# Differences and token sums of a seven-product feed-forward block, moved from GpSimd to VectorE

## The chip, the cores and the metric

The kernel runs on one core of a Trainium2 chip. The metric is the time of one execution on the device in microseconds (us), lower is better. TensorE multiplies, VectorE, ScalarE and GpSimd do elementwise work, and SyncE issues the loads of the weights. In the profile they stand as PE, DVE, ACT, POOL and SP.

## What is computed

Two small transformer stacks over 512 tokens of width 1024. The part that matters here is the feed-forward block (FFN) of the second stack, which runs four times:

```
D_FF = 2816

def swiglu(x, w_gu, w_down):
    g, u = jnp.split(x @ w_gu, 2, axis=-1)
    return (jax.nn.silu(g) * u) @ w_down

x = layer_norm_2(DN_ALPHA * x + 0.5 * swiglu(x, ffn_w_gu[layer, 0], ffn_w_down[layer, 0]), ...)
...
x = layer_norm_2(DN_ALPHA * x + 0.5 * swiglu(x, ffn_w_gu[layer, 1], ffn_w_down[layer, 1]), ...)
```

## The kernel before

All products are in float32 split into a high and a low part: ScalarE copies a weight block to its high part (`high`), VectorE subtracts to get the low part (`low`), and TensorE does three matmuls for each pair (`mm3`). The tokens stand transposed in XTH and XTL.

An FFN has 11 column units of 256 gate and 256 up columns. Unit 0 is done plainly (`first`, two panels of weights). Units 1 to 10 each take two panels of 1 MB, one of gate columns and one of up columns, into the two buffers RAW (raw0, raw1). A unit's 2 x 2 blocks (tokens in two halves, depth in two halves, b11 and b21 of gate, b12 and b22 of up) are multiplied by seven products instead of eight. Product n of unit u needs weight factor n: factors 0 and 1 are b11 and b21 as loaded, 5 is b22, and 2, 3, 4, 6 are differences. Difference 3 is b12 - b11 and is put over b11; difference 2 is b22 minus difference 3; difference 4 is b22 - b12, over b12; difference 6 is b21 minus difference 2. Products 2 to 5 use four sums of token blocks (sum 2, 1, 3, 4), made once per FFN and split into high and low parts too. Each product is 24 matmuls of 256 columns.

Before the change GpSimd makes sum 3 and then all differences of units 1 to 10 in `differences(l, i, s)`; differences 2 and 6 go to two blocks in the token area (DIFF2, DIFF4). VectorE makes sums 1, 2 and 4 in `token_sums()`.

Nothing sorts the work: each engine runs its queue in the order in which the program was written. Factor q (counted through all units, seven each) goes into one of five slots (`tiles["slots"][q % 5]`); ScalarE and VectorE prepare factor q + 5 at step q, so factors 0, 1, 2 of unit u + 1 come at steps 2, 3, 4 of unit u, and its factors 3 and 4 at steps 5 and 6.

ScalarE's steps of a unit: after products 0, 2, 3, 4 it copies a bank to a snapshot (L1752), after product 2 it also applies silu, after product 6 it applies silu to bank A; each step ends with the copy of factor q + 5 (`high`, L1712). The snapshot after product 0 waits for the hidden product of the unit before (L2312), and product 2 waits for that snapshot. VectorE's steps: after product 1 a sum (L2307), after product 5 a sum (L2310), the first hidden half (L2312) and a sum (L2315), after product 6 the second hidden half (L2318); each step ends with the low part of factor q + 5 (`low`, L2249).

SyncE loads the panels in order. The gate panel of unit u + 1 waits for factor 3 and difference 6 of unit u, its up panel for factor 5 of unit u:

```
sp.wait_ge(sem["factor_ready"], at("factor_ready", ((l, i), u, 5 if half else 3)))
if half == 0:
    sp.wait_ge(sem["differences"], at("differences", ((l, i), u, 6)))
```

Of the kernel before, what the change touches and what calls it, by code (L numbers as in the profile page):

```python
# [15 lines left out]
F32 = mybir.dt.float32  # L16
# [5 lines left out]
P = 128  # L22
# [42 lines left out]
class Counts:  # L65
# [40 lines left out]
    unit_done factor_high factor_ready sum_ready sum3_ready sum_high sum_split snapped gate_summed unit_gated unit_hidden differences  # L106
# [99 lines left out]
def build(nc, A, out, scratch, ctx, counts):  # L206
# [39 lines left out]
    def unit_tiles(l, i, sums, slot, spare, hidden):  # L246
# [10 lines left out]
        tiles["slot"] = at("unit_slot", [P, 2048], slot, F32R)  # L257
        tiles["hidden"] = [at(f"hidden{u}", [P, 2, SEQ], b) for u, b in enumerate(hidden)]
# [163 lines left out]
    def factor(f, q):  # L422
# [6 lines left out]
        src = (gate_raw[:, 0:1024], gate_raw[:, 1024:2048], DIFF2, gate_raw[:, 0:1024], up_raw[:, 0:1024],  # L429
# [9 lines left out]
    DIFF2, DIFF4 = (SPARE[i][:, 0:4, 256:512] for i in range(2))  # L439
# [993 lines left out]
    def _(act):  # L1433
# [258 lines left out]
        def ffn(l, i):  # L1692
# [44 lines left out]
            high(4)  # L1737
            for q in range(count):
# [142 lines left out]
    def _(dve):  # L1881
# [358 lines left out]
        def ffn(l, i, s):  # L2240
# [11 lines left out]
            def token_sums():  # L2252

                def x(high, k0, t0):
                    return (XTH if high else XTL)[:, k0:k0 + 4, t0:t0 + 256].bitcast(F32)

                def end(n, a, b, op):
                    dve.tensor_tensor(tiles["sum"][n][:], a, b, op).then_inc(sem["sum_ready"], step("sum_ready", (f, n)))  # L2260
                    dve.wait_ge(sem["sum_ready"], at("sum_ready", (f, n)))
# [497 lines left out]
```

## Time and profile before

| | us |
|---|---|
| median of 3 runs | 3047.17 |
| lowest and highest run | 3044.32, 3047.51 |
| the profiled execution | 3049.26 |
| its span on the core | 3047.5 |
| TensorE busy in the span | 2891.3 (95%) |
| VectorE busy | 1655.5 (54%) |
| ScalarE busy | 1265.2 (42%) |
| GpSimd busy | 585.4 (19%) |

The busy shares are averages over stages with different limits. The four FFNs' units run from about 1062 to 1310, 1624 to 1880, 2064 to 2310 and 2670 to 2920 us. A wait in the trace is put down to the instruction that came last.

### The profile page before, as it was taken

How to read it: one execution, taken by the hardware profiler on the slowest of the kernel's cores; microseconds unless marked ns; L12 is line 12 of the kernel's file. 1: busy time of each engine (PE TensorE's matmuls, PEld its weight loads, DVE VectorE, ACT ScalarE, POOL GpSimd, SP SyncE). 2: the span in 40 equal slices, each digit the busy share in tenths (PEclk: the TensorE clock that was granted, in tenths of full speed). 3: DMA queues.
4: the chain of work that ended last, by engine and by line, in shares of the span. 5: the costliest groups of instructions: out<-in, count | busy, mean ns of one | idle time of the engine just before them, and what ended most of it. 6: DMA issues, size and time to landing. Idle time of an engine off the chain costs nothing.

```text
span 3047.5 us, 43223 instructions
## 1 busy us (share of the span) xinstructions
PE 2891.3 (95%) x18236; PEld 2534.4 (83%) x18236; DVE 1655.5 (54%) x2087; ACT 1265.2 (42%) x2081; POOL 585.4 (19%) x325
## 2 busy tenths in 40 slices
PE   7999999999999979999998999997999999989998
PEld 6888887788888779888777998887998876889987
DVE  4364343333335786644668656247655458676653
ACT  3323234444444344432654444234444248444441
POOL 1000000020000054500004442024440011054410
PEclk9999999999999999999999999998999999989999
DMA  5323222222222213233221323351323330222331
GB/s 197 131 98 110 97 97 83 84 77 77 76 86 72 97 63 104 84 111 101 69 70 56 99 96 111 104 148 56 104 91 111 85 96 2 70 69 93 101 108 72
DMA packets 186258, 278.68 MB, mean 91 GB/s; under 512 B 29578, under 2 KB 127034, under 8 KB 185936
## 3 DMA queue, kind: packets, MB, share of 16 engines
q1 hardware_dynamic: 177024, 247.17, 25.1%
q0 software_dynamic: 9040, 28.73, 3.0%
q8 instruction: 145, 2.38, 0.3%
q14 instruction: 49, 0.40, 0.0%
HBM read 271.56 MB, written 4.25 MB: 91 GB/s over the span
## 4 chain that ended last, share of the span: by engine, by line
PE 64%; DVE 13%; DMA 7%; issue 6%; POOL 6%; ACT 3%; POOLq 0%; SPq 0%; DVEq 0%; ACTq 0%
PE bank L664 17%; PE bank L666 17%; PE bank L665 17%; DMA raw<-in_ffn_w_gu 6%; POOL raw L2555 3%; POOL xt_spare L2555 3%; DVE w_low L2249 2%; DVE w_high L2249 2%; PE bank L802 2%; PE bank L890 1%; PE bank L858 1%; DVE sum L2260 1%; PE bank L874 1%; PE bank L822 1%; PE bank L811 1%
## 5 line engine op out<-in xcount | busy, mean ns | idle before, releaser
L1894 DVE TENSOR_TENSOR w_low<-raw,w_high 128x2048 fp32r<-128x2048 f32 (+1 forms) x132 | 296.1, 2243 | 663.5 <-ACT w_high L1450 657.1
L1450 ACT ACTIVATE w_high<-raw 128x2048 fp32r<-128x2048 f32 (+1 forms) x132 | 247.2, 1874 | 529.4 <-PE bank L666 522.9
L664 PE MATMUL bank<-xt_high,w_high 128*128 128x512 f32 (+1 forms) x1128 | 407.8, 361 | 3.7 <-DVE w_high L2249 2.8
L666 PE MATMUL bank<-xt_high,w_low 128*128 128x512 f32 (+1 forms) x1128 | 402.6, 357 | 0.0
L665 PE MATMUL bank<-xt_low,w_high 128*128 128x512 f32 (+1 forms) x1128 | 399.2, 354 | 0.0
L2523 POOL TENSOR_TENSOR small<-small 128x1 f32<-128x1 f32 (+1 forms) x43 | 25.3, 588 | 1233.4 <-DVE small L1919 1195.0
L664 PE MATMUL bank<-w_high,hidden_high 128*128 128x512 f32 x640 | 249.3, 390 | 0.0
L666 PE MATMUL bank<-w_high,hidden_low 128*128 128x512 f32 x640 | 249.0, 389 | 0.0
L665 PE MATMUL bank<-w_low,hidden_high 128*128 128x512 f32 x640 | 249.0, 389 | 0.0
L664 PEld LDWEIGHTS bank<-xt_high,w_high 128*128 128x128 f32 x1128 | 213.3, 189 | 40.7 <-issue 12.5
L666 PEld LDWEIGHTS bank<-xt_high,w_low 128*128 128x128 f32 x1128 | 216.6, 192 | 31.2
L665 PEld LDWEIGHTS bank<-xt_low,w_high 128*128 128x128 f32 x1128 | 213.7, 189 | 27.1
L2555 POOL TENSOR_TENSOR raw<-raw,raw 128x1024 f32<-128x1024 f32 x40 | 114.9, 2872 | 441.5 <-DMA raw<-in_ffn_w_gu 430.0
L1752 ACT ACTIVATE snapshot<-bank 128x512 f32<-128x512 f32 x160 | 95.0, 594 | 200.6 <-DVE hidden L2312 103.8
L664 PE MATMUL bank<-sum_high,w_low 128*128 128x256 f32 x512 | 150.2, 293 | 26.5 <-ACT snapshot L1752 26.5
L664 PE MATMUL bank<-sum_high,w_high 128*128 128x256 f32 x512 | 148.6, 290 | 22.0 <-ACT snapshot L1752 20.0
L664 PE MATMUL bank<-xt_high,w_low 128*128 128x256 f32 x384 | 112.9, 294 | 57.0 <-ACT snapshot L1734 57.0
L666 PE MATMUL bank<-sum_high,w_low 128*128 128x256 f32 x512 | 148.9, 291 | 0.0
L665 PE MATMUL bank<-sum_low,w_low 128*128 128x256 f32 x512 | 148.9, 291 | 0.0
L665 PE MATMUL bank<-sum_low,w_high 128*128 128x256 f32 x512 | 147.2, 287 | 0.0
L666 PE MATMUL bank<-sum_high,w_high 128*128 128x256 f32 x512 | 147.0, 287 | 0.0
L665 PEld LDWEIGHTS bank<-w_low,hidden_high 128*128 128x128 f32 x640 | 120.2, 188 | 24.9
(439 smaller groups left out, 7681.2 us busy)
## 6 DMA issues: line engine op xcount, KB each, us to landing
raw<-in_ffn_w_gu SPq DMA_DIRECT2D x80, 1024.0 KB, 5.3
raw<-in_ffn_w_down SPq DMA_DIRECT2D x44, 1024.0 KB, 4.9
raw<-in_b_w_in SPq DMA_DIRECT2D x40, 1024.0 KB, 5.1
raw<-in_a_w_in SPq DMA_DIRECT2D x24, 1024.0 KB, 5.1
raw<-in_a_w_out SPq DMA_DIRECT2D x8, 1024.0 KB, 4.9
raw<-in_ffn_w_gu SPq DMA_DIRECT2D x16, 512.0 KB, 5.5
raw<-in_w_out SPq DMA_DIRECT2D x5, 1024.0 KB, 5.0
raw<-in_w_mem_kv SPq DMA_DIRECT2D x4, 1024.0 KB, 5.3
```

Source lines behind the costliest of these rows:

```text
L664: pe.matmul(o, lh, rh, start=start, stop=False, skip_group_check=True)
L665: pe.matmul(o, lh, rl, start=False, stop=False, skip_group_check=True)
L666: return pe.matmul(o, ll, rh, start=False, stop=stop, skip_group_check=True)
L802: ins = pe.matmul(ps[4 + m % 2][:, a:b], q, k, start=True, stop=True)
L811: ins = pe.transpose(ps[6][0:w, i * P:(i + 1) * P], SBs[m % 4][:, a:a + w], ident[:])
L822: ins = pe.matmul(ps[7][half:half + 64, x * P:x * P + P], v, PTs[m % 4][:, a:a + P], start=start, stop=stop)
L858: ins = pe.matmul(ps[n % 4][:, r["lo"]:r["hi"]], r["q"], r["k"], start=True, stop=r["more"] is None)
L1450: act.activation(homes[n][0][:, 0:w], RAW[n % 2][:, 0:w], ACT.Copy).then_inc(sem["w_high_ready"], step("w_high_ready", n))
L1752: act.activation(SNAP[to][:].rearrange("p a n -> p (a n)"), bank[:], ACT.Copy).then_inc(sem["snapped"], step("snapped", (f, u, n)))
L1894: dve.tensor_tensor(homes[n][1][:, 0:w], RAW[n % 2][:, 0:w], homes[n][0][:, 0:w].bitcast(F32), ALU.subtract).then_inc(sem["w_low_ready"], ...
L2249: dve.tensor_tensor(dst, src, high.bitcast(F32), ALU.subtract).then_inc(sem["factor_ready"], step("factor_ready", key))
L2555: pool.tensor_tensor(dst, a, b, ALU.subtract).then_inc(sem["differences"], step("differences", (f, u, n)))
```

## The change

GpSimd no longer works for the FFNs. VectorE makes sums 1 and 2 first, then the rest of the entry, sum 3 and sum 4 where their products come; it makes the differences in the order of the products, differences 3 and 2 of unit u + 1 in step 4 of unit u, difference 4 in step 6, and difference 6 in step 0 of unit u + 1 itself. Difference 2 has a block of its own (`tiles["difference"]`). ScalarE's entry is put in the same order. SyncE's waits are written as before. The diff's core, first the blocks, then ScalarE's queue, VectorE's and GpSimd's:

```
-    DIFF2, DIFF4 = (SPARE[i][:, 0:4, 256:512] for i in range(2))
+    DIFF4 = SPARE[0][:, 0:4, 256:512]
...
             prepare(ids["first", l, i][-1])
             high(0)
             high(1)
-            for n in SUM_ORDER:
-                if n == 3:
-                    act.wait_ge(sem["sum3_ready"], at("sum3_ready", f))
-                else:
-                    act.wait_ge(sem["sum_ready"], at("sum_ready", (f, n)))
...
+            sum_high(2)
             for j in range(2):
                 act.wait_ge(sem["product_done"], at("product_done", ("acc", ("first", l, i), j)))
                 act.activation(SNAP[j][:].rearrange("p a n -> p (a n)"), ps[j][:], ACT.Silu).then_inc(sem["gate_read"], step("gate_read", (f, j)))
+            high(2)
+            sum_high(1)
             high(3)
-            high(2)
-            high(4)
             for q in range(count):
...
+                if q == 0:
+                    sum_high(3)
+                    high(4)
+                if q == 1:
+                    sum_high(4)
                 if q + 5 < count:
                     high(q + 5)
...
+            def difference(u, n):
...
+                if n == 3:
+                    dve.wait_ge(sem[f"panel_loaded{up % 2}"], at(f"panel_loaded{up % 2}", up))
+                    dve.wait_ge(sem["factor_ready"], at("factor_ready", (f, u, 0)))
+                    ins = dve.tensor_tensor(b11, b12, b11, ALU.subtract)
+                if n == 2:
...
+                    ins = dve.tensor_tensor(t2, b22, b11, ALU.subtract)
+                if n == 4:
+                    ins = dve.tensor_tensor(b12, b22, b12, ALU.subtract)
+                if n == 6:
...
+                    ins = dve.tensor_tensor(DIFF4, deep(b21), tiles["difference"][:], ALU.subtract)
+                ins.then_inc(sem["differences"], step("differences", (f, u, n)))
+                dve.wait_ge(sem["differences"], at("differences", (f, u, n)))
...
+            token_sum(1)
+            token_sum(2)
             low(0)
             low(1)
-            token_sums()
...
+            difference(1, 3)
+            difference(1, 2)
+            sum_low(2)
             for j in range(2):
...
+            low(2)
+            sum_low(1)
             low(3)
-            low(2)
-            low(4)
+            token_sum(3)
+            difference(1, 4)
             for q in range(count):
...
+                if q == 0:
+                    sum_low(3)
+                    low(4)
+                    token_sum(4)
+                if q == 1:
+                    sum_low(4)
+                if n == 4 and u + 1 < UNITS:
+                    difference(u + 1, 3)
+                    difference(u + 1, 2)
+                if n == 6 and u + 1 < UNITS:
+                    difference(u + 1, 4)
                 if q + 5 < count:
                     low(q + 5)
+                if n == 0:
+                    if u == 1:
+                        dve.wait_ge(sem["product_done"], at("product_done", ("panel", ids["first", l, i][1])))
+                    difference(u, 6)
...
-        def differences(l, i, s):
...
-                put(3, b11, b12, b11)
...
-                put(2, DIFF2, b22, b11)
-                put(4, b12, b22, b12)
...
-                put(6, DIFF4, b21, DIFF2)
```

Three places of the engines' order. In these rows each tile's name ends in a number of its own; xt_spare0 and xt_spare1 hold differences 2 and 6 before, xt_spare0 and difference_00 hold 6 and 2 now; w_high0, w_high1, w_low0, w_low1 and unit_slot are the five factor slots.

GpSimd at the entry of the first FFN, before: the end of sum 3 and the differences 3, 2, 4, 6 of unit 1. Its queue has none of these now.

```order
L2542 TENSOR_TENSOR sum3_00_77<-sum3_00_77,xt_low_53 128x1024 [waits pool_step]
L2555 TENSOR_TENSOR raw0_61<-raw1_62,raw0_61 128x1024 [waits factor_ready,panel_loaded1,sum3_ready]
L2555 TENSOR_TENSOR xt_spare0_54<-raw1_62,raw0_61 128x4x256 [waits sum_ready,product_done,differences]
L2555 TENSOR_TENSOR raw1_62<-raw1_62 128x1024 [waits differences]
L2555 TENSOR_TENSOR xt_spare1_55<-raw0_61,xt_spare0_54 128x4x256 [waits differences]
```

All rows of this kind are gone from GpSimd's queue; those of units 2 to 10 were like the last four.

VectorE from step 4 of unit 1 to step 1 of unit 2, before (the first row is the low part of factor 2 of unit 2, the last but one that of its factor 5):

```order
L2249 TENSOR_TENSOR unit_slot_00_81<-xt_spare0_54,unit_slot_00_81 128x1024 [waits factor_high]
L2310 TENSOR_TENSOR snapshot1_254<-bank1,snapshot1_254 128x512 [waits snapped,unit_done]
L2312 TENSOR_TENSOR hidden1_00_83<-snapshot1_254,snapshot0_253 128x2x256 [waits unit_gated,dve_step]
L2315 TENSOR_TENSOR snapshot2_255<-snapshot2_255,snapshot3_256 128x512 [waits snapped]
L2249 TENSOR_TENSOR w_high0_63<-raw0_61,w_high0_63 128x1024 [waits factor_high,dve_step]
L2318 TENSOR_TENSOR hidden1_00_83<-snapshot2_255,gate_late_257 128x2x256 [waits unit_gated]
L2249 TENSOR_TENSOR w_low0_65<-raw1_62,w_low0_65 128x1024 [waits factor_high]
L2249 TENSOR_TENSOR w_high1_64<-raw1_62,w_high1_64 128x1024 [waits factor_high]
L2307 TENSOR_TENSOR snapshot0_253<-bank6,snapshot0_253 128x512 [waits snapped,unit_done]
```

The same stretch now, from difference 3 of unit 2 to its difference 6:

```order
L2298 TENSOR_TENSOR raw0_61<-raw1_62,raw0_61 128x1024 [waits factor_ready,panel_loaded1]
L2302 TENSOR_TENSOR difference_00_82<-raw1_62,raw0_61 128x1024 [waits factor_ready,differences]
L2255 TENSOR_TENSOR unit_slot_00_81<-difference_00_82,unit_slot_00_81 128x1024 [waits factor_high,differences]
L2352 TENSOR_TENSOR snapshot1_258<-bank1,snapshot1_258 128x512 [waits snapped,unit_done]
L2354 TENSOR_TENSOR hidden1_00_84<-snapshot1_258,snapshot0_257 128x2x256 [waits unit_gated,dve_step]
L2357 TENSOR_TENSOR snapshot2_259<-snapshot2_259,snapshot3_260 128x512 [waits snapped]
L2255 TENSOR_TENSOR w_high0_63<-raw0_61,w_high0_63 128x1024 [waits factor_high,dve_step]
L2360 TENSOR_TENSOR hidden1_00_84<-snapshot2_259,gate_late_261 128x2x256 [waits unit_gated]
L2304 TENSOR_TENSOR raw1_62<-raw1_62 128x1024
L2255 TENSOR_TENSOR w_low0_65<-raw1_62,w_low0_65 128x1024 [waits factor_high,differences]
L2255 TENSOR_TENSOR w_high1_64<-raw1_62,w_high1_64 128x1024 [waits factor_high]
L2308 TENSOR_TENSOR xt_spare0_54<-raw0_61,difference_00_82 128x4x256 [waits factor_ready]
```

Four rows came in: L2298 and L2302 (differences 3 and 2) ahead of the low part of factor 2, L2304 (difference 4) ahead of that of factor 4, and L2308 (difference 6) behind that of factor 5.

VectorE at the entry of the first FFN, before, from the low parts of the four sums to step 1 of unit 1:

```order
L2284 TENSOR_TENSOR sum2_low_00_70<-sum2_00_71,sum2_high_00_69 128x1024 [waits sum_high,sum_ready]
L2284 TENSOR_TENSOR sum1_low_00_73<-sum1_00_74,sum1_high_00_72 128x1024 [waits sum_high]
L2284 TENSOR_TENSOR sum3_low_00_76<-sum3_00_77,sum3_high_00_75 128x1024 [waits sum_high]
L2284 TENSOR_TENSOR sum4_low_00_79<-sum4_00_80,sum4_high_00_78 128x1024 [waits sum_high]
L2290 TENSOR_TENSOR hidden0_00_82<-bank2,snapshot0_253 128x512 [waits gate_read,product_done]
L2290 TENSOR_TENSOR hidden0_00_82<-bank3,snapshot1_254 128x512 [waits gate_read,product_done]
L2249 TENSOR_TENSOR w_low1_66<-raw0_61,w_low1_66 128x1024 [waits factor_high,up_read]
L2249 TENSOR_TENSOR w_high1_64<-xt_spare0_54,w_high1_64 128x1024 [waits factor_high]
L2249 TENSOR_TENSOR unit_slot_00_81<-raw1_62,unit_slot_00_81 128x1024 [waits factor_high]
L2249 TENSOR_TENSOR w_high0_63<-raw1_62,w_high0_63 128x1024 [waits factor_high]
L2307 TENSOR_TENSOR snapshot0_253<-bank0,snapshot0_253 128x512 [waits snapped,unit_done]
```

The same place now, from sum 3 to step 1 of unit 1 (the low parts of sums 2 and 1 and of factors 2 and 3 stand ahead of these rows):

```order
L2272 TENSOR_TENSOR sum3_00_77<-xt_high_52 128x1024
L2273 TENSOR_TENSOR sum3_00_77<-sum3_00_77,xt_low_53 128x1024 [waits dve_step]
L2274 TENSOR_TENSOR sum3_00_77<-sum3_00_77,xt_low_53 128x1024 [waits dve_step]
L2304 TENSOR_TENSOR raw1_62<-raw1_62 128x1024 [waits sum_ready]
L2285 TENSOR_TENSOR sum3_low_00_76<-sum3_00_77,sum3_high_00_75 128x1024 [waits sum_high,differences]
L2255 TENSOR_TENSOR unit_slot_00_81<-raw1_62,unit_slot_00_81 128x1024 [waits factor_high]
L2277 TENSOR_TENSOR sum4_00_80<-xt_high_52,sum2_high_00_69 128x1024
L2278 TENSOR_TENSOR sum4_00_80<-sum4_00_80,xt_low_53 128x1024 [waits dve_step]
L2279 TENSOR_TENSOR sum4_00_80<-sum4_00_80,sum2_low_00_70 128x1024 [waits dve_step]
L2255 TENSOR_TENSOR w_high0_63<-raw1_62,w_high0_63 128x1024 [waits factor_high,sum_ready]
L2308 TENSOR_TENSOR xt_spare0_54<-raw0_61,difference_00_82 128x4x256 [waits product_done]
L2349 TENSOR_TENSOR snapshot0_257<-bank0,snapshot0_257 128x512 [waits snapped,unit_done,differences]
```

Sums 3 and 4 and difference 4 moved in ahead of the low parts of factors 4 and 5, and difference 6 of unit 1 stands behind them, ahead of the sum of step 1.

## Rows read from the trace of the kernel before

**Rows 1.** Busy time by stretch, first FFN: us, busy (instructions) by engine, clock, DMA.

```profile
1116.20:1294.39 178.19, 165.17 (x1349) 163.58 (x1348) 112.84 (x97) 82.80 (x105) 86.24 (x32) 0.99 0.29 95
```

**Rows 2.** Timeline of TensorE: start us, us, engine, line, operation, out<-in, shape.

```profile
1076.87 0.28 PE L665 MATMUL bank<-xt_low,w_high 128*128 128x256 f32 x1
1076.99 0.28 PE L666 MATMUL bank<-xt_high,w_high 128*128 128x256 f32 x1
```

**Rows 3.** Timeline of ScalarE: first snapshots of units 2 and 10, three FFNs.

```profile
1116.20 0.60 ACT L1752 ACTIVATE snapshot<-bank 128x512 f32<-128x512 f32 x1 [2.90 <-DVE hidden L2312]
...
1294.39 0.60 ACT L1752 ACTIVATE snapshot<-bank 128x512 f32<-128x512 f32 x1 [2.88 <-DVE hidden L2312]
...
1678.08 0.60 ACT L1752 ACTIVATE snapshot<-bank 128x512 f32<-128x512 f32 x1 [2.89 <-DVE hidden L2312]
...
1858.05 0.60 ACT L1752 ACTIVATE snapshot<-bank 128x512 f32<-128x512 f32 x1 [2.88 <-DVE hidden L2312]
...
2724.28 0.60 ACT L1752 ACTIVATE snapshot<-bank 128x512 f32<-128x512 f32 x1 [2.89 <-DVE hidden L2312]
...
2904.26 0.60 ACT L1752 ACTIVATE snapshot<-bank 128x512 f32<-128x512 f32 x1 [2.87 <-DVE hidden L2312]
```

**Rows 4.** Timeline of TensorE: at the entry, and at product 2 of unit 4.

```profile
1089.78 0.55 PE L664 MATMUL bank<-xt_high,w_low 128*128 128x256 f32 x1 [12.51 <-ACT snapshot L1734]
...
1161.39 0.36 PE L664 MATMUL bank<-sum_high,w_low 128*128 128x256 f32 x1 [2.23 <-ACT snapshot L1752]
```

**Rows 5.** Timeline of ScalarE, SyncE, VectorE and GpSimd between units 2 and 3.

```profile
1116.70 1.05 ACT L1712 ACTIVATE w_high<-raw 128x1024 fp32r<-128x1024 f32 x1
1117.64 1.05 ACT L1712 ACTIVATE w_low<-xt_spare 128x1024 fp32r<-128x1024 f32 x1
...
1117.99 0.37 SPq L653 DMA_DIRECT2D raw<-in_ffn_w_gu  x1
...
1119.62 1.22 DVE L2249 TENSOR_TENSOR w_high<-raw,w_high 128x1024 fp32r<-128x1024 f32 x1
1120.76 0.68 DVE L2307 TENSOR_TENSOR snapshot<-bank,snapshot 128x512 f32<-128x512 f32 x1
1120.87 0.37 SPq L653 DMA_DIRECT2D raw<-in_ffn_w_gu  x1
...
1126.13 2.94 POOL L2555 TENSOR_TENSOR raw<-raw,raw 128x1024 f32<-128x1024 f32 x1 [10.58 <-DMA raw<-in_ffn_w_gu]
1129.15 2.40 POOL L2555 TENSOR_TENSOR xt_spare<-raw,raw 128x1024 f32<-128x1024 f32 x1
...
1132.68 2.44 DVE L2249 TENSOR_TENSOR w_low<-xt_spare,w_low 128x1024 fp32r<-128x1024 f32 x1 [5.87 <-ACT w_low L1712]
...
1135.77 2.17 DVE L2312 TENSOR_TENSOR hidden<-snapshot,snapshot 128x512 f32<-128x512 f32 x1
```

**Rows 6.** Timeline of VectorE at the entry of the first FFN.

```profile
1062.37 1.22 DVE L2249 TENSOR_TENSOR w_high<-raw,w_high 128x1024 fp32r<-128x1024 f32 x1
...
1066.85 3.42 DVE L2265 TENSOR_TENSOR sum<-xt_high 128x1024 f32<-128x1024 f32 x1
...
1076.99 1.23 DVE L2268 TENSOR_TENSOR sum<-sum,xt_high 128x1024 f32<-128x1024 f32 x1
```

**Rows 7.** TensorE by stretch: us, busy (instructions), granted clock, DMA share, GB/s.

```profile
1089.70:1092.00 2.30, 2.22 (x10) 0.50 0.00 0
1160.00:1168.00 8.00, 6.61 (x43) 0.79 0.56 182
1120.00:1123.00 3.00, 3.00 (x27) 1.00 1.04 355
```

**Rows 8.** The page's DMA issues (KB, median us to landing), and the chain's longest load.

```profile
raw<-in_ffn_w_gu SPq DMA_DIRECT2D x80, 1024.0 KB, 5.3
...
1795.38 7.00 DMA raw<-in_ffn_w_gu
```

More of the change, by code:

```diff
@@ L428, in factor @@
         slot = FFN[f]["slots"][q % 5]
-        src = (gate_raw[:, 0:1024], gate_raw[:, 1024:2048], DIFF2, gate_raw[:, 0:1024], up_raw[:, 0:1024],
+        src = (gate_raw[:, 0:1024], gate_raw[:, 1024:2048], FFN[f]["difference"][:], gate_raw[:, 0:1024], up_raw[:, 0:1024],
                up_raw[:, 1024:2048], DIFF4)[n]
@@ L2250, in low, with x @@
                                   ALU.subtract).then_inc(sem["factor_ready"], step("factor_ready", key))
[L2252 to L2261, printed above, removed]
-                dve.wait_ge(sem["xt_ready"], at("xt_ready", (s, TT - 1)))
-                s1, s2, s4 = (tiles["sum"][n][:] for n in (1, 2, 4))
-                link(dve.tensor_tensor(s1, x(True, 0, 256), x(True, 4, 256), ALU.add))
-                link(dve.tensor_tensor(s1, s1, x(False, 0, 256), ALU.add))
-                end(1, s1, x(False, 4, 256), ALU.add)
-                link(dve.tensor_tensor(s2, s1, x(True, 0, 0), ALU.subtract))
-                end(2, s2, x(False, 0, 0), ALU.subtract)
-                link(dve.tensor_tensor(s4, x(True, 4, 0), s2, ALU.subtract))
-                end(4, s4, x(False, 4, 0), ALU.add)
+            def x(high, k0, t0):
+                return (XTH if high else XTL)[:, k0:k0 + 4, t0:t0 + 256].bitcast(F32)
@@ L2531, in roots @@
                     root((s, t, "x"))
-        def differences(l, i, s):
-            f = (l, i)
-            high, low, out = XTH, XTL, FFN[f]["sum"][3][:]
-            pool.wait_ge(sem["xt_ready"], at("xt_ready", (s, TT - 1)))
-            link(pool.tensor_tensor(out, high[:, 0:4, 0:256].bitcast(F32), high[:, 0:4, 256:512].bitcast(F32), ALU.subtract))
-            link(pool.tensor_tensor(out, out, low[:, 0:4, 0:256].bitcast(F32), ALU.add))
-            pool.tensor_tensor(out, out, low[:, 0:4, 256:512].bitcast(F32),
-                               ALU.subtract).then_inc(sem["sum3_ready"], step("sum3_ready", f))
-            pool.wait_ge(sem["sum3_ready"], at("sum3_ready", f))
-            def deep(x):
-                return x.rearrange("p (k n) -> p k n", k=4)
-            for u in range(1, UNITS):
-                g, up = ids["unit", l, i, u]
-                b11, b21 = deep(RAW[g % 2][:, 0:1024]), deep(RAW[g % 2][:, 1024:2048])
-                b12, b22 = deep(RAW[up % 2][:, 0:1024]), deep(RAW[up % 2][:, 1024:2048])
-                def put(n, dst, a, b):
-                    pool.tensor_tensor(dst, a, b, ALU.subtract).then_inc(sem["differences"], step("differences", (f, u, n)))
-                    pool.wait_ge(sem["differences"], at("differences", (f, u, n)))
-                pool.wait_ge(sem[f"panel_loaded{up % 2}"], at(f"panel_loaded{up % 2}", up))
-                pool.wait_ge(sem["factor_ready"], at("factor_ready", (f, u, 0)))
-                put(3, b11, b12, b11)
-                if u == 1:
-                    pool.wait_ge(sem["product_done"], at("product_done", ("panel", ids["first", l, i][1])))
-                    pool.wait_ge(sem["sum_ready"], at("sum_ready", (f, 1)))
-                else:
-                    pool.wait_ge(sem["factor_ready"], at("factor_ready", (f, u - 1, 2)))
-                put(2, DIFF2, b22, b11)
-                put(4, b12, b22, b12)
-                if u > 1:
-                    pool.wait_ge(sem["factor_ready"], at("factor_ready", (f, u - 1, 6)))
-                put(6, DIFF4, b21, DIFF2)
         gains("s0", *GAINS["s0"])
@@ L2622, in _ @@
         gains("l00", *GAINS["l00"])
-        differences(0, 0, "s2")
         roots("l00")
@@ L2642, in _ @@
         gains("l02", *GAINS["l02"])
-        differences(0, 1, "l01")
         roots("l02")
@@ L2664, in _ @@
         gains("l10", *GAINS["l10"])
-        pool.wait_ge(sem["cmp_halves_done"], at("cmp_halves_done"))
-        differences(1, 0, "l02")
         roots("l10")
@@ L2688, in _ @@
         gains("l12", *GAINS["l12"])
-        differences(1, 1, "l11")
         roots("l12")
```

43 lines of the change are left out of this document (38 added, 5 removed).

## The prediction

> **What bounds the kernel now.** The change touches only the four feed-forward blocks (FFNs), so I read those: first the busy time of each engine over units 2 to 10 of the first FFN, then what stands ahead of TensorE there, then the steps one by one. In 178.19 us TensorE is busy 165.17, VectorE 112.84, GpSimd 86.24, ScalarE 82.80 [rows 1]: TensorE is nearest to full, but does not set the pace. Its matmuls follow each other every 0.12 us [rows 2], so the 7 x 24 of a unit need 20.16 us. ScalarE's first snapshot of a unit (call its start S; it frees bank A for the third product) returns after (1294.39 - 1116.20)/8 = 22.27 us in the first FFN, and after 22.50 in the second and in the fourth [rows 3]; the third is taken like these three, mean 22.42. So 2.3 us per unit are a wait, and the rows of TensorE name it: the third product waits 2.23 us for that snapshot [rows 4].
>
> What closes the loop is seen between units 2 and 3. VectorE's low part of factor 5 (1119.62 to 1120.84) frees the up half's buffer; the next up panel is issued at 1120.87 and lands at 1126.1; GpSimd subtracts 2.94 us and again 2.40; ScalarE's copy and VectorE's low part of factor 2 (2.44) follow, and behind that stands, in VectorE's own queue, the hidden product L2312 (2.17), for which the snapshot waits [rows 5]. The gate panel had been issued at 1117.99, 2.9 us ahead of the up panel [rows 5]: that lead matters below.
>
> The second loss is at each FFN's entry. With GpSimd reading SBUF beside it, a two-input VectorE operation of 1024 columns takes 3.42 us; in a gap of GpSimd's it takes 1.23 [rows 6]. The seven sum operations therefore hold ScalarE's queue, and TensorE stands 12.51 us [rows 4], after which its granted clock is 0.50, the lower of its two levels (1.2 GHz) [rows 7].
>
> **The change, part by part.** Off GpSimd: 40 units x 4 differences and 4 x 3 operations for sum 3. On VectorE the nearest row is the same shape of operation beside no GpSimd work, 1.23 us [rows 6]; with its own completion waited for I take 1.25 apart, and 1.14 apart where nothing is waited for (1119.62 to 1120.76 [rows 5]). Bounds: 1.14 and 1.26; 3.42 stays out, since GpSimd reads no large tile in these stretches any more. VectorE then has, of each unit's 24 us, 11 x 1.2 + 4 x 0.7 = 16 us of work, less than TensorE's 20.16, so it is no bound by its sum. It can be one by its order.
>
> The Trainium skill, "SBUF — State Buffer", Who interferes with whom, says that VectorE with two SBUF inputs and GpSimd reading SBUF exclude each other for whole instructions; 3.42 against 1.23 us agrees. "GPSIMD Engine Reference", 3.1 Elementwise, has GpSimd 1.96 times slower at such an operation; 2.40 against 1.23 us agrees [rows 5, 6]. By these two rules alone the move is pure gain; the first rival prices that.
>
> *Entry.* VectorE is free at 1062.4 (it starts the low part of factor 0 there [rows 6]). Its new queue up to difference 6 of unit 1 is 15 operations at 1.25 (eleven of sums, four differences), 9 low parts at 1.14 and two hidden products at 0.6: 18.75 + 10.3 + 1.2 = 30.2 us, so difference 6 ends at 1092.6. TensorE now gets its gate snapshots at once and runs products 0 to 3 of unit 1 without the 12.51 us stop. But product 4 needs the snapshot after product 2, and ScalarE has that behind its copy of factor 6, which waits for difference 6: 1092.6 + 0.1 + 1.0 = 1093.7, while product 3 is done at about 1086. So a stop of 8 us at product 1 of unit 1 gone, and one of about 8 us at product 4 put in its place.
>
> *The unit loop.* New in VectorE's order: the sixth difference of unit u is on VectorE behind the low part of its factor 5, and the gate panel of unit u+1 waits for it on SyncE's queue, the up panel behind that. So both panels go out together, and the gate panel has lost its lead. Step by step from S, with ScalarE 1.05 per copy (0.94 to 0.95 apart) and 0.5 per snapshot, hand-overs 0.03 to 0.1 [rows 5]:
> - snapshot 0.50, copy of factor 5 1.05 + 0.04, its low part 1.14, difference 6 1.22: ends at S + 3.95.
> - gate panel: issue 0.03, load 5.4, hand-over 0.07. The page's median is 5.3, the up panel above took 5.2 and the slowest on the chain 7.0 [rows 8]; 5.4 lies by the median. S + 9.45.
> - on ScalarE copy of factor 0 (0.95), snapshot after product 3 (0.50), copy of factor 1 (1.09); on VectorE its low part (1.14): S + 13.13. The up panel moves behind the gate panel at 355 GB/s [rows 7], about 3.0 us more, and is there at S + 12.4, just before.
> - differences 3 and 2 (1.25 + 1.22), copy of factor 2 (0.1 + 1.05 + 0.04), low part 1.14: S + 17.93.
> - L2310, L2312, L2315 under their new numbers (0.71 + 0.60 + 0.71; L2312 no longer shares with GpSimd), low part of factor 3 1.14, second hidden half 0.60, difference 4 1.22: S + 22.91.
> - copy of factor 4 (0.1 + 0.95), and only then, in ScalarE's queue, the next unit's first snapshot: S + 24.0.
>
> 24.0 us against 22.42. TensorE's product 5 starts when the snapshot after product 3 is out (S + 11.1 instead of about 9.5) and the next product 2 waits about 2 us more; TensorE's own 20.16 us fit inside. Set against the loop of before: the two differences take 2.47 for 5.4 us, and the low part of factor 2 and L2312 1.74 for 4.5, together 5.7 less. Against that stand difference 6 (1.2), two copies, a snapshot and a low part that the gate panel's late load puts ahead of difference 3 (3.7), and difference 4, its copy, the snapshot and a copy where only one low part stood ahead of that of factor 5 (3.9 for 1.1). The load is about 0.4 shorter than the up panel's was. Sum +1.6.
>
> *Second difference in its own block.* It lets unit 1's difference 2 go ahead of the end of the first products; in later units nobody waited for that buffer. Its worth is in the entry sum.
>
> *The sum.* First snapshot of unit 2: difference 6 + 20.05 (the loop without its first 3.95) = 1112.6, against 1116.20 before [rows 3]: 3.6 us earlier, taken for all four entries, -14.4 us. Eight unit periods per FFN: 32 x (24.0 - 22.42) = +50.6. At the end the down projection's first panel waits for unit 10's difference 6 too: an estimate of 0 to 1 us each, +2. Together +38.2. The profiled execution took 3049.26 us (span 3047.5), which gives 3087.5; the median of the runs is 3047.17, 2.1 lower, which gives 3085.
>
> Bounds of the loop: with loads at 5.2 and hand-overs at the low end 23.5 us, 3069; with a gate load of 6.5, near the slow end, 25.1 us, 3120. The entry is uncertain by 2 us each, 8 in all.
>
> **The rivals.**
> Faster: the loop closes inside TensorE's own time. Then a unit costs 20.16 us and its hand-overs, 20.3, 32 x (20.3 - 22.42) = -68, with the entry -14.4: about 2965. For it: 5.4 us of GpSimd and 3.3 us of shared time leave the chain. Against it: it decides at 3.7 us less than my 24.0, and needs the gate panel to be early, which SyncE's wait for difference 6 forbids. This is what the two pages' rules would give.
>
> About equal: the loop comes out at 22.5 to 23 because something I put in series overlaps (the up panel and not the copies is last, or a copy slips ahead): between 32 x 0.1 and 32 x 0.6, less 12.4: some 3038 to 3054. For it: a score of small steps each 0.03 to 0.1 us; against it: both queues are in order and each step needs the one before.
>
> Slower still: the two stops per unit, about 1.7 and 2 us, lower the clock. After the 2.23 us stop the granted clock of a stretch of 8 us was 0.79 [rows 7], which is 3.4 us of it at the lower level (1.2 GHz) and 1.7 us of work lost. If that happens at both stops, TensorE loses 3.4 us and no longer fits in the loop: 25.4 us, 3130. Against it: stops under 2 us mostly left the clock alone, and the first of the two losses is taken up by the second stop.
>
> **How the numbers follow.** My forecast (loop 23.3 to 25.1) has 0.76, faster 0.09, about equal 0.09, slower still 0.06. The likeliest time is 3085. The range from 3050 to 3113 leaves out the faster rival, most of the equal one and the clock's. A measurement of this kernel tells 0.2% (6 us) from no change; half of the equal rival lies inside that, a third below: faster 0.12, same 0.06, slower 0.82.
>
> **What would show it.** Right: the start of a unit's first snapshot returns every 24 us; SyncE issues gate and up panel 0.4 us apart; the wait ahead of difference 3 is for its factor's copy or the panel; VectorE's operations of 1024 columns all take 1.2 us; TensorE's 12.5 us stop is gone and one of about 8 us stands at product 4 of unit 1. Wrong: unit periods under 22.5, a gate panel issued ahead of difference 6, or VectorE operations of 2 us and more.

## The result, and the profile after

The changed kernel takes 3081.95 us (median of 4 runs, 3080.08 to 3083.24); the kernel before, run beside it, 3046.77 (4 runs). The ratio is 1.0116, 95% interval 1.0099 to 1.0134: slower by 1.2%, 35 us. The interval leaves out 1, so the change did slow the kernel. Predicted were 3085 us, range 3050 to 3113, slower with a chance of 0.82.

First the busy times of the page after, and the head of its chain of work that ended last.

```profile
PE 2904.7 (94%) x18236; PEld 2544.3 (83%) x18236; DVE 1719.4 (56%) x2263; ACT 1258.2 (41%) x2081; POOL 101.7 (3%) x153
...
PE 67%; DVE 15%; issue 7%; ACT 5%; DMA 4%; POOL 0%; SPq 0%; DVEq 0%; ACTq 0%; POOLq 0%
```

GpSimd is nearly empty, VectorE 56% busy: no engine but TensorE is near its limit. Yet a third of the chain is not TensorE's. Where that third lies is seen over units 2 to 10 of the first FFN, the stretch of [rows 1] (columns: us; busy us with the count of instructions of PE, PEld, DVE, ACT, POOL; granted clock, DMA share, GB/s).

```profile
1112.23:1304.86 192.63, 167.87 (x1344) 165.08 (x1344) 131.19 (x128) 80.44 (x105) 0.00 (x0) 0.98 0.27 88
```

The same eight units take 192.63 us, where [rows 1] had 178.19. The difference is a wait, since TensorE's busy time is nearly the same (167.87 for 165.17). VectorE gained 18 us of work and has 61 us free.

The beginnings of the units are ScalarE's first snapshots, as in [rows 3]. After the change, in the first, second and fourth FFN (start us, us, engine, line, operation, out<-in, shape):

```profile
1112.23 0.58 ACT L1753 ACTIVATE snapshot<-bank 128x512 f32<-128x512 f32 x1
...
1304.86 0.58 ACT L1753 ACTIVATE snapshot<-bank 128x512 f32<-128x512 f32 x1
...
1683.63 0.58 ACT L1753 ACTIVATE snapshot<-bank 128x512 f32<-128x512 f32 x1
...
1875.57 0.58 ACT L1753 ACTIVATE snapshot<-bank 128x512 f32<-128x512 f32 x1
...
2744.71 0.58 ACT L1753 ACTIVATE snapshot<-bank 128x512 f32<-128x512 f32 x1
...
2934.54 0.58 ACT L1753 ACTIVATE snapshot<-bank 128x512 f32<-128x512 f32 x1
```

One unit returns after 24.08, 23.99 and 23.73 us; the third FFN gives 23.92. The mean over 32 units is 23.93 us, and 22.47 before. Unit 2 begins 3.6 us earlier than in [rows 3], measured from the end of the transposed tokens' split in each kernel: 50.16 for 53.75 us in the first FFN, 14.6 us less over the four.

One loop read closely, between units 3 and 4: ScalarE's snapshot that begins it, VectorE's difference 6, SyncE's two panels, and the way from the gate panel's landing to the next snapshot (the last row but one is the low part of factor 3). In brackets is the idle time just ahead and what ended it.

```profile
1136.29 0.58 ACT L1753 ACTIVATE snapshot<-bank 128x512 f32<-128x512 f32 x1
...
1138.99 1.22 DVE L2308 TENSOR_TENSOR xt_spare<-raw,difference 128x1024 f32<-128x1024 f32 x1
...
1140.29 1.00 SPq L654 DMA_DIRECT2D raw<-in_ffn_w_gu  x2
...
1147.19 1.06 ACT L1713 ACTIVATE w_low<-raw 128x1024 fp32r<-128x1024 f32 x1 [4.46 <-DMA raw<-in_ffn_w_gu]
...
1150.86 1.22 DVE L2298 TENSOR_TENSOR raw<-raw,raw 128x1024 f32<-128x1024 f32 x1
1152.11 1.23 DVE L2302 TENSOR_TENSOR difference<-raw,raw 128x1024 f32<-128x1024 f32 x1
1154.53 1.23 DVE L2255 TENSOR_TENSOR w_low<-difference,w_low 128x1024 fp32r<-128x1024 f32 x1 [1.20 <-ACT w_low L1713]
1155.67 0.68 DVE L2352 TENSOR_TENSOR snapshot<-bank,snapshot 128x512 f32<-128x512 f32 x1
...
1157.72 1.23 DVE L2255 TENSOR_TENSOR unit_slot<-raw,unit_slot 128x1024 fp32r<-128x1024 f32 x1
...
1159.47 1.22 DVE L2304 TENSOR_TENSOR raw<-raw 128x1024 f32<-128x1024 f32 x1
```

Difference 6 ends at 1140.21 and the gate panel is issued at 1140.29; the up panel goes with it (two issues in that row). In [rows 5] the gate panel had left 1.8 us after its snapshot and 2.9 ahead of the up panel; here it leaves 4.0 after it. ScalarE stands 4.46 us until the gate panel lands, and everything down to difference 4 follows in two queues that are in order. (This load is one of the two slowest of the 32, so this unit is longer than the others: 25.39 us.) TensorE pays with two stops in this unit, 1.78 us at product 2 and 1.52 at product 5. SyncE's own waits over the first FFN name the same step (line, waited for: us in total, times, longest):

```profile
SPq L645 <- DVE xt_spare L2308: 246.9, 10, 41.0
```

At the entry TensorE's stops that answer to [rows 4], and the clock that answers to [rows 7]:

```profile
1094.17 0.55 PE L665 MATMUL bank<-sum_high,unit_slot 128*128 128x256 f32 x1 [8.65 <-ACT snapshot L1753]
...
1112.95 0.36 PE L665 MATMUL bank<-sum_high,unit_slot 128*128 128x256 f32 x1 [1.83 <-ACT snapshot L1753]
...
1094.20:1098.00 3.80, 3.80 (x21) 3.80 (x22) 1.29 (x2) 0.66 (x2) 0.00 (x0) 0.61 1.04 352
```

The 12.51 us stop is gone, and one of 8.65 us stands at product 4 of unit 1 (8.65 in the second and fourth FFN too, 11.18 in the third). After it too the granted clock is low, 0.61 over 3.8 us, so for most of that stretch TensorE ran at the lower of its two levels (1.2 GHz).

### The profile page after: what moved, and what is told of

It reads as the page before. It is cut to its first block, busy times and chain, and to the rows that moved or that the text cites. A ratio compares the mean times of both kernels' runs of the same rounds, so it can differ in the third digit from the quotient of the medians.

```text
span 3077.9 us, 43267 instructions
## 1 busy us (share of the span) xinstructions
PE 2904.7 (94%) x18236; PEld 2544.3 (83%) x18236; DVE 1719.4 (56%) x2263; ACT 1258.2 (41%) x2081; POOL 101.7 (3%) x153
## 4 chain that ended last, share of the span: by engine, by line
PE 67%; DVE 15%; issue 7%; ACT 5%; DMA 4%; POOL 0%; SPq 0%; DVEq 0%; ACTq 0%; POOLq 0%
PE bank L665 18%; PE bank L667 18%; PE bank L666 18%; DMA raw<-in_ffn_w_gu 4%; DVE difference L2302 2%; DVE raw L2298 2%; PE bank L803 2%; DVE raw L2304 2%; ACT snapshot L1753 1%; PE bank L891 1%; ACT w_high L1713 1%; PE bank L859 1%; ACT w_low L1713 1%; PE bank L875 1%; PE bank L823 1%
## 5 line engine op out<-in xcount | busy, mean ns | idle before, releaser
L665 PEld LDWEIGHTS bank<-xt_high,w_high 128*128 128x128 f32 x1128 | 213.7, 189 | 40.4 <-issue 12.5
L2255 DVE TENSOR_TENSOR w_low<-raw,w_low 128x1024 fp32r<-128x1024 f32 x80 | 98.0, 1225 | 93.8 <-ACT w_low L1713 91.1
L2255 DVE TENSOR_TENSOR w_high<-raw,w_high 128x1024 fp32r<-128x1024 f32 x80 | 98.0, 1225 | 90.3 <-ACT w_high L1713 88.0
L665 PEld LDWEIGHTS bank<-sum_high,w_low 128*128 128x128 f32 x512 | 104.2, 204 | 44.1 <-issue 43.9
L667 PEld LDWEIGHTS bank<-w_high,hidden_low 128*128 128x128 f32 x640 | 120.1, 188 | 24.9
```

The source lines that it names most:

```text
L665: pe.matmul(o, lh, rh, start=start, stop=False, skip_group_check=True)
L667: return pe.matmul(o, ll, rh, start=False, stop=stop, skip_group_check=True)
L2255: dve.tensor_tensor(dst, src, high.bitcast(F32), ALU.subtract).then_inc(sem["factor_ready"], step("factor_ready", key))
```

## The experiments

The theory: the unit is a loop from difference 6 over the gate panel's load to differences 3, 2 and 4 and back, and the place of difference 6 in VectorE's queue sets its length. The rivals: VectorE's fuller queue sets it, wherever difference 6 stands; or the move off GpSimd, or the new block, costs time by itself. Where an expectation says "units 2 to 8", the edit reaches units 2 to 10; eight is the number of periods between the first snapshots of units 2 and 10. The medians of the kernel before in these sets were 3046.77 (e1 to e4), 3046.08 (e5 to e7) and 3044.38 us (e8).

**e1: difference 6 right behind difference 2.**

```diff
                 if n == 4 and u + 1 < UNITS:
                     difference(u + 1, 3)
                     difference(u + 1, 2)
+                    difference(u + 1, 6)
...
-                if n == 0:
-                    if u == 1:
-                        dve.wait_ge(sem["product_done"], ...)
+                if q == 0:
+                    dve.wait_ge(sem["product_done"], ...)
                     difference(u, 6)
```

> Difference 6 of units 2 to 8 is written right behind difference 2 of the same unit, in product 4 of the unit ahead of it; all else as in the changed kernel, so the same instructions run on the same engines. Theory (the unit's period is the loop from difference 6 over the gate panel's load to the next difference 3, and the place of difference 6 on VectorE sets it): difference 6 then ends some 8 us earlier, the gate panel has its lead over the up panel back, and the loop falls under TensorE's 20.3 us a unit, so that TensorE's work sets the period. A unit takes 20.3 to 20.8 us and not 23.9, 4 x 8 x 3.4 = 109 us less: 2960 to 2990 us. Rival A (it is VectorE's filled queue, or the work moved to it, that holds the products up, wherever difference 6 stands): 23 us or more a unit, 3050 us or more. Rival B (the next link of the loop, VectorE's waits for the copies of factors 2 and 4 on ScalarE, takes over): 21.5 to 22.5 a unit, 3000 to 3040 us.

Measured: 2967.58 us (2966.54 to 2968.83), ratio to before 0.9735 (0.9721 to 0.9750). One moved instruction takes 114 us from the changed kernel, and makes it 79 us faster than the kernel before. The chain of e1's page and its first FFN from unit 2 to unit 10:

```profile
PE 87%; DVE 8%; issue 2%; ACT 2%; DMA 1%; POOL 0%; SPq 0%; POOLq 0%; DVEq 0%; ACTq 0%
...
1112.56:1275.71 163.15, 162.38 (x1340) 161.19 (x1341) 130.45 (x128) 82.02 (x106) 0.00 (x0) 1.00 0.32 104
```

A unit takes 163.15/8 = 20.39 us, and TensorE is busy in 162.38 of the 163.15. VectorE has the same 130 us of work in the stretch as in the changed kernel, so its amount of work was never the bound. The loop's head in e1 is turned round (ScalarE, VectorE and SyncE around unit 3's first snapshot; the first two rows are the copy of factor 2 and difference 6 of unit 3, the third is the low part of its factor 3):

```profile
1124.54 1.06 ACT L1713 ACTIVATE w_low<-difference 128x1024 fp32r<-128x1024 f32 x1 [1.75 <-DVE difference L2302]
...
1124.54 1.23 DVE L2308 TENSOR_TENSOR xt_spare<-raw,difference 128x1024 f32<-128x1024 f32 x1
...
1128.99 1.23 DVE L2255 TENSOR_TENSOR w_high<-raw,w_high 128x1024 fp32r<-128x1024 f32 x1
...
1130.24 0.37 SPq L654 DMA_DIRECT2D raw<-in_ffn_w_gu  x1
...
1132.95 0.58 ACT L1753 ACTIVATE snapshot<-bank 128x512 f32<-128x512 f32 x1
...
1135.76 0.37 SPq L654 DMA_DIRECT2D raw<-in_ffn_w_gu  x1
```

The gate panel now leaves 2.71 us ahead of the snapshot, not 4.0 behind it, and 5.52 ahead of the up panel. It leaves when the low part of factor 3 ends (1130.22), the other thing that SyncE waits for; difference 6 had ended at 1125.77. So it is in all 32 units of e1, and in all of the kernel before; in the changed kernel difference 6 ends last in all 32, 6.7 us after that low part (1158.95 in the unit shown above, 2.73 us ahead of the next snapshot as in e1). An even earlier difference 6 would free nothing more. From the gate panel's landing to the next snapshot it takes 18.0 us for 14.6 in the changed kernel: 3.4 us of slack. The copy of factor 2 waits 1.75 us for its difference. Rival A falls by the time and by VectorE's equal work, rival B by the unit's 20.39 us, which is TensorE's own time.

**e2: difference 6 one instruction earlier. e3: one place later.** In both, unit 1's stays where it was.

```diff
                 if q == 1:
                     sum_low(4)
...
+                if n == 0 and u > 1:        # e2; in e3: if n == 1 and u > 1
+                    difference(u, 6)
                 if q + 5 < count:
                     low(q + 5)
...
-                if n == 0:
...
+                if q == 0:
...
                     difference(u, 6)
```

> Difference 6 of units 2 to 8 moves by one instruction: ahead of the low part of factor 5 in product 0 and not behind it. Theory: the loop from difference 6 to difference 6 loses what stood between the snapshot and it, one low part of 1.23 us and its wait, 1.2 to 1.6 us a unit: 22.3 to 22.7 us a unit, 4 x 8 x 1.2 to 1.6 = 38 to 51 us less, 3030 to 3045 us. Rival A (VectorE's filled queue, or TensorE's waits for low parts, set the unit): no change, 3078 to 3086 us, or slower, since low part 5 comes later.

Measured: 3047.09 us (3044.45 to 3052.49), 35 less than the changed kernel, and level with the kernel before (1.000, 0.9991 to 1.0010). The direction is the theory's; the size missed its range by 2 us. A unit takes 22.83 us, 1.10 less, not 1.2 to 1.6.

> Difference 6 of units 2 to 8 moves the other way: from product 0 to product 1, behind the sum of the first accumulator and ahead of the low part of factor 6. Theory: it then also waits for product 1's bank and the sum, which ends 0.6 us or more behind the place it has now; each such delay goes into the gate panel's issue and so into the unit: 24.5 us a unit or more, 4 x 8 x 0.6 = 19 us or more on top, 3095 to 3140 us. Rival A (the place of difference 6 does not set the unit): 3078 to 3086 us.

Measured: 3095.97 us (3094.22 to 3097.01), 14 more, at the lower end of what was expected; a unit takes 24.39 us, 0.46 more, a little under the 24.5 or more expected. SyncE's issue and the snapshot ahead of it show how the place sets the issue (e2, then e3, both between units 3 and 4; the changed kernel is above):

```profile
1135.04 0.58 ACT L1753 ACTIVATE snapshot<-bank 128x512 f32<-128x512 f32 x1
...
1137.67 0.37 SPq L654 DMA_DIRECT2D raw<-in_ffn_w_gu  x1
```

```profile
1137.64 0.58 ACT L1753 ACTIVATE snapshot<-bank 128x512 f32<-128x512 f32 x1
...
1142.23 0.37 SPq L654 DMA_DIRECT2D raw<-in_ffn_w_gu  x1
```

From snapshot to gate issue: 2.63, 4.00 and 4.59 us in e2, the changed kernel and e3 (median and mean of 32 units agree to 0.01). So e2 did win 1.37 us there. It lost 0.16 of it in the gate panel's load, whose mean rose from 5.37 to 5.53 us in these traces, and 0.10 behind the landing: in 10 of its 32 units difference 3 waits for the up panel, which follows the gate panel by 1.21 us; in the changed kernel in 3 of 32. e3 lost 0.59 and won 0.08 of it back in the load and 0.05 behind the landing. The table has the three parts, which make up the unit.

| us per unit, mean of 32 | before | changed | e1 | e2 | e3 | e4 |
|---|---|---|---|---|---|---|
| snapshot to gate issue | 1.79 | 4.00 | -2.71 | 2.63 | 4.59 | 1.80 |
| gate panel's load | 5.47 | 5.37 | 5.14 | 5.53 | 5.29 | 5.40 |
| landing to next snapshot | 15.21 | 14.56 | 18.00 | 14.66 | 14.51 | 15.21 |
| unit | 22.47 | 23.93 | 20.44 | 22.83 | 24.39 | 22.40 |

(The issues, landings and starts are read from the trace unit by unit.) Against the kernel before, these parts are a count and not the loop itself: there difference 3 waits for the up panel in all 32 units, as in [rows 5]. Along the loop that bounds each kernel, difference 3 starts 10.65 us after the snapshot before and 13.11 us after the change, 2.46 later; from it to the next snapshot it takes 11.82 and 10.82 us, 1.00 less.

**e4: the entry's part alone.** Unit 1's differences and all sums on VectorE, the differences of units 2 to 10 back on GpSimd.

```diff
-                if n == 4 and u + 1 < UNITS:
-                    difference(u + 1, 3)
-                    difference(u + 1, 2)
-                if n == 6 and u + 1 < UNITS:
-                    difference(u + 1, 4)
...
+            for u in range(2, UNITS):
...
+                put(3, b11, b12, b11)
...
+                put(2, t2, b22, b11)
+                put(4, b12, b22, b12)
...
+                put(6, DIFF4, b21, t2)
```

> The entry's part alone: unit 1's four differences and all token sums on VectorE in the order of the changed kernel, the second difference in its own block; the differences of units 2 to 8 on GpSimd as in the kernel before, with that kernel's waits. Theory (the change has two parts with opposite signs): the entry keeps its gain, 14 to 15 us over the four blocks, and units 2 to 8 run at the kernel before's 22.5 us: 3028 to 3036 us, the fastest of these but one. Rival A (the gain at the entry comes with the whole, or the unit's loss lies in the second difference's own block or in the order of the copies): 23.5 us or more a unit, 3065 us or more.

Measured: 3035.67 us (3033.88 to 3039.66), ratio 0.9960 (0.9945 to 0.9975). The entry's gain is 12.5 us in its trace, a little under the 14 to 15 expected, and the unit is 22.40 us, that of the kernel before. The two parts of the change have opposite signs: the entry's gain is there without the rest, and the rest, 3081.95 - 3035.67 = 46.3 us, is the units' loss.

**e5: the second difference of units 2 to 10 back in the old block.**

```diff
-    DIFF4 = SPARE[0][:, 0:4, 256:512]
+    DIFF2, DIFF4 = (SPARE[i][:, 0:4, 256:512] for i in (1, 0))
...
-                t2 = tiles["difference"][:].rearrange("p k n -> p (k n)")
+                t2 = tiles["difference"][:] if u == 1 else DIFF2
```

> The second difference's own block undone for the units: units 2 to 8 write their second difference into the block that the kernel before used, unit 1 keeps the new block; order and engines as in the changed kernel. Theory (the block matters at the entry alone, where the old one still holds tokens that sum 3 needs): units stay at 23.9 us, 3076 to 3088 us. Rival (the new block itself costs or saves time, by its place in the memory beside the other operands): the units move by 0.3 us or more, which is 10 us or more of the total.

Measured: 3081.94 us (3078.89 to 3083.35), a unit of 23.95. The block's place costs and gives nothing in the units. At the entry it can't be taken away alone: with sum 3 behind difference 2 in VectorE's order, the old block still holds tokens that sum 3 reads. That was not tried.

**e6: the kernel before, difference 6 ahead of difference 4 on GpSimd.**

```diff
+                if u == 1:
+                    put(4, b12, b22, b12)
                 if u > 1:
                     pool.wait_ge(sem["factor_ready"], ...)
                 put(6, DIFF4, b21, DIFF2)
+                if u > 1:
+                    put(4, b12, b22, b12)
```

> The kernel before, with one exchange on GpSimd: in units 2 to 8 difference 6 runs ahead of difference 4. It asks whether the order that shortened the changed kernel's unit does it on GpSimd too. Theory: no. In the trace of the kernel before SyncE's gate panel goes out at 1139.82, when the low part of factor 3 ends (1138.58 + 1.23 us), and difference 6 had ended at 1137.39 already; an earlier difference 6 frees nothing, and difference 4, then some 3 us later, ends at about 1137.5, 0.5 us late for the copy of factor 4 ahead of the next first snapshot: 0 to 0.6 us a unit more, 3045 to 3067 us. Rival (the place of difference 6 is what bounds the unit, on either engine, so the order alone would have done): 20.4 to 21.5 us a unit, 2980 to 3015 us.

Measured: 3050.93 us (3046.65 to 3053.74), ratio 1.0016 (1.0006 to 1.0025); a unit takes 22.51 us. No gain; the time is 0.2% longer. GpSimd, VectorE and SyncE of e6 between units 2 and 3:

```profile
1132.18 2.42 POOL L2555 TENSOR_TENSOR xt_spare<-raw,xt_spare 128x1024 f32<-128x1024 f32 x1
...
1139.14 1.23 DVE L2249 TENSOR_TENSOR w_high<-raw,w_high 128x1024 fp32r<-128x1024 f32 x1
...
1140.39 0.37 SPq L653 DMA_DIRECT2D raw<-in_ffn_w_gu  x1
```

Difference 6 is done at 1134.60, but the gate panel goes at 1140.39, when the low part of factor 3 ends (1140.37). So the order alone would not have done: on GpSimd the low part of factor 3 is the later of SyncE's two releases, and the panel leaves 1.44 us behind the snapshot in e6, 1.79 in the kernel before. With the differences on VectorE that low part ends 2.7 us ahead of the snapshot. That VectorE's 1.22 us for GpSimd's 2.4 to 3.3, and the end of the sharing, bring that about is argued from the rows; no run changes them one at a time in the units.

**e7: e1 with another entry.** Difference 6 of unit 1 ahead of sum 4, the low part of sum 4 behind that of factor 5.

```diff
                     low(4)
+                    dve.wait_ge(sem["product_done"], ...)
+                    difference(u, 6)
                     token_sum(4)
-                if q == 1:
-                    sum_low(4)
...
                 if q == 0:
-                    dve.wait_ge(sem["product_done"], ...)
-                    difference(u, 6)
+                    sum_low(4)
```

> The kernel of run e1 with unit 1's entry in another order: difference 6 of unit 1 ahead of sum 4, and the low part of sum 4 right behind the low part of factor 5. Theory: in e1 TensorE stops 8.64 us ahead of product 4 of unit 1, which waits for the low part of sum 4 (1093.36 to 1094.58), and 1.92 us in unit 2, on the chain that begins with difference 6's end at 1092.72. Now the low part of sum 4 ends some 0.6 us earlier even with difference 6 ahead of it (sum of the pieces by 1.23 us each), and difference 6 ends at 1087.9, so the second stop goes: 0.6 + 1.9 = 2.5 us per block, 10 us in all: 2955 to 2962 us. Rival (the second stop has another cause, or the first grows by the exchange): 2964 to 2972 us.

Measured: 2956.22 us (2954.86 to 2958.32), ratio 0.9705 (0.9690 to 0.9719), the fastest of all: 11.4 us less than e1. The sum came out, its parts did not. The two stops in the first FFN, e1 and then e7:

```profile
1094.39 0.55 PE L665 MATMUL bank<-sum_high,unit_slot 128*128 128x256 f32 x1 [8.65 <-ACT snapshot L1753]
...
1113.28 0.36 PE L665 MATMUL bank<-sum_high,unit_slot 128*128 128x256 f32 x1 [1.93 <-ACT snapshot L1753]
```

```profile
1094.38 0.55 PE L665 MATMUL bank<-sum_high,unit_slot 128*128 128x256 f32 x1 [8.46 <-ACT snapshot L1753]
...
1110.63 0.36 PE L665 MATMUL bank<-sum_high,unit_slot 128*128 128x256 f32 x1 [0.31 <-ACT snapshot L1753]
```

The first stop went from 8.65 to 8.46 us and not to 8.0. It was put down to the low part of sum 4, but it ends with ScalarE's snapshot after product 2, which starts at 1093.71 in both: in e1 behind the copy of factor 6, which waits for difference 6, in e7 behind the copy of sum 4, which waits for VectorE's sum 4. The second went from 1.93 to 0.31. TensorE starts again at the same time in both and has no other stop over 0.25 us, yet it is at the second one 1.03 us sooner in e7 (1110.32 for 1111.35). That came from the clock (stretches behind the first stop, e1 and then e7, columns as above):

```profile
1094.00:1098.00 4.00, 3.60 (x17) 3.64 (x18) 1.71 (x2) 0.84 (x3) 0.00 (x0) 0.50 1.05 333
1098.00:1102.00 4.00, 3.94 (x29) 3.77 (x29) 2.73 (x3) 2.95 (x4) 0.00 (x0) 0.87 0.58 186
```

```profile
1094.00:1098.00 4.00, 3.62 (x19) 3.65 (x20) 3.28 (x5) 3.30 (x5) 0.00 (x0) 0.58 0.80 262
1098.00:1102.00 4.00, 4.00 (x36) 4.00 (x35) 3.93 (x4) 1.10 (x2) 0.00 (x0) 1.00 0.00 0
```

In e7 TensorE is back at its upper level (2.4 GHz) some 1.7 us sooner, and does 36 matmuls where e1 does 29.

**e8: e7 with sum 3 back on GpSimd.**

```diff
-            token_sum(3)
...
+            link(pool.tensor_tensor(out, high[:, 0:4, 0:256]..., high[:, 0:4, 256:512]..., ALU.subtract))
+            link(pool.tensor_tensor(out, out, low[:, 0:4, 0:256]..., ALU.add))
+            pool.tensor_tensor(out, out, low[:, 0:4, 256:512]..., ALU.subtract)
```

> The kernel of run e7 with sum 3 (three operations per block) given back to GpSimd, at the place it had in the kernel before; VectorE's queue at the entry is shorter by 3 x 1.25 = 3.75 us, and GpSimd reads large tiles beside it for some 10 us. Theory (while both work on such tiles they take turns, as rows 6 show): in those 10 us VectorE gets 4 operations done and not 8, 4.9 us lost, 3.75 saved, so the queue's end at the entry comes 1.2 us later and TensorE's products 2 and 3 wait some 3 us that they did not: 1 to 3 us per block later, 2958 to 2969 us. VectorE's rows beside GpSimd show 3.2 to 3.4 us. Rival (GpSimd's work beside VectorE is nearly free, and VectorE's filled queue is all that counts at the entry): the stop at product 4 is 3 to 3.75 us shorter per block, 2939 to 2946 us.

Measured: 2959.94 us (2959.55 to 2961.17), ratio 0.9725 (0.9712 to 0.9738). The rival's 2939 to 2946 falls. GpSimd and VectorE beside each other in e8, first FFN (the last row is GpSimd in the third FFN):

```profile
1065.99 3.26 POOL L2597 TENSOR_TENSOR sum<-sum,xt_low 128x1024 f32<-128x1024 f32 x1
...
1063.69 3.30 DVE L2269 TENSOR_TENSOR sum<-sum,xt_low 128x1024 f32<-128x1024 f32 x1
1067.03 3.31 DVE L2270 TENSOR_TENSOR sum<-sum,xt_low 128x1024 f32<-128x1024 f32 x1
1070.37 3.31 DVE L2272 TENSOR_TENSOR sum<-sum,xt_high 128x1024 f32<-128x1024 f32 x1
1073.72 1.22 DVE L2273 TENSOR_TENSOR sum<-sum,xt_low 128x1024 f32<-128x1024 f32 x1
...
2008.25 2.40 POOL L2597 TENSOR_TENSOR sum<-sum,xt_low 128x1024 f32<-128x1024 f32 x1
```

VectorE's operations take 3.3 us beside GpSimd and 1.22 as soon as it is done, as in [rows 6]. Three such operations lose 6.2 us, three moved away save 3.8, and unit 2 begins 2.47 us later than in e7 in the first, second and fourth FFN (49.91 for 47.44 us from the end of the tokens' split). The third FFN goes the other way: there GpSimd makes sum 3 from 2005.79 on, when VectorE's sums 1 and 2 are done (2005.27), VectorE's operations of 1024 columns all take 1.23 us or less, and unit 2 begins 3.80 us sooner than in e7 (93.64 for 97.44 us). So the rival's 3 to 3.75 us came out where the two do not meet, and 3 x 2.47 - 3.80 = 3.6 us are the 3.7 between the medians of e7 and e8. That TensorE's new stop comes at products 2 and 3 was wrong: in those three FFNs it stands at product 0, 1.92 us.

## Why the prediction was right, point by point

| term | predicted, us | measured in the trace, us |
|---|---|---|
| entry, 4 FFNs | -14.4 | -14.6 (-3.59, -3.66, -3.77, -3.62) |
| units, 32 | +50.6 (24.0 - 22.42) | +46.6 (23.93 - 22.47) |
| the FFNs' ends (unit 10's first snapshot to the last matmul of the down projection) | +2 | -0.2 |
| sum | +38.2 | +31.8; the spans differ by 30.4 (-1.3 lies outside these terms), the medians by 35.2 |

The mechanism and the signs are the predicted ones. That the median came within 3 us is in part luck: by the two traces the forecast's sum was 6 to 8 us too large, and the change of the medians is 5 us more than that of the spans, because the profiled run of before was 2 us above its median and that of the changed kernel 2 us below.

- **The entry.** Difference 6 of unit 1 was to end at 1092.6 and ends at 1092.50; unit 2's first snapshot was to come at 1112.6 and comes at 1112.23. The queue was counted right, and so was the stop of about 8 us at product 4 (8.65; 11.18 in the third FFN, where the stop of before had been longer as well, 16.60).
- **The loop.** Step by step in the rows of the unit shown above: difference 6 ends at S + 3.92 (3.95 predicted), the gate panel leaves at S + 4.00 (3.98), from the copy that starts with the landing to difference 3 it is 3.67 us (3.68), from there to the operation behind factor 2's low part 4.81 (4.80), to the end of difference 4 another 5.02 (4.98), and 0.99 to the next snapshot (1.09). Only the load varies: the median is 5.20 us, 5.4 was taken. In the unit shown it took 6.89, and that unit lasted 25.39 us.
- **The step that was mis-sized** is the old period: 22.42 was assumed from three FFNs, and with the third, which was not looked at (22.62), it is 22.47. That and the loop's 0.07 make the 4 us of that term. The ends' 2 us were an estimate, and not there.
- **The faster rival** (TensorE's own pace, about 2965 us) was refused because SyncE's wait for difference 6 forbids an early gate panel. e1 shows that this place was the reason: with it moved, the rival's time came out, 2967.58. The two rules that the prediction set beside that rival are both borne out as durations: GpSimd's operation takes about twice VectorE's ("GPSIMD Engine Reference", 3.1 Elementwise, in the Trainium skill; 2.40 against 1.23 us [rows 5, 6]), and the two take turns (the Trainium skill, "SBUF — State Buffer", Who interferes with whom; 3.31 against 1.22 us in e8, and 1.22 again in its third FFN, where they do not meet). They tell how long an operation takes, not what is queued behind it.
- **The about-equal rival** asked for a step in series that overlaps; none does. e2 gives its time, 3047, by taking one away.
- **The slower-still rival** (the clock): over units 2 to 10 the granted clock was 0.98 in the first two FFNs and 0.95 in the third and fourth, where most stops ahead of product 2, 1.7 to 2.3 us each, were followed by a stretch at the lower level (0.72 over the next 6 us). So its premise came true for one of the two stops in about half of all units, but the fourth FFN has the shortest unit, 23.73 us, and the mean stayed at 23.93, not 25.4. TensorE's busy 167.87 of 192.63 us in the first FFN (172.95 of 189.83 in the fourth) leave room for what the clock takes there.

What the prediction called the gate panel's lost lead is the whole of the loss: the gate panel goes out 2.21 us later in the unit, difference 3 starts 2.46 us later, and the faster operations behind it give 1.00 of that back.

## What to carry to other kernels

When work moves to a faster engine's in-order queue, look at what it sets free, not only at what it takes: here an instruction of 1.2 us that gates a load stood nine places too late in the queue, and that decided between 1.2% slower and 2.6% faster. One place of the nine was worth 35 us (e2); once the other release, the low part of factor 3, comes later, as in e1, a still earlier place frees nothing. Put an instruction that releases a buffer for a load as early as its operands allow, ahead of work whose reader is not waiting; then check by the table of the loop (release to issue, load, landing to next release) that the engine to be kept busy is the longest.

## What was not expected of the hardware

The gate panel's 1 MB load has two habits. Its median is 5.0 to 5.3 us in all kernels, but 7 of 32 loads took over 6 us in the kernel before and in e2, 2 in the changed kernel, none in e3, 1 in e1 (one trace each; e4 to e8 have 4, 3, 8, 2 and 2). Where the up panel is issued 0.41 us behind it, the up panel pays (7.74 us from issue to landing, median); where it is issued 5.52 us behind, in e1, it takes 5.10. Why the slow gate loads come with some spacings of the two (1.21 us in e2; 2.87 in the kernel before, e4 and e6) and hardly with others (0.41 and 5.52) stays open; each lengthens the unit it falls in by nearly its excess as long as the loop is the bound, and by nothing in most units of e1, where TensorE is.
